# Input projection, attention and output projection as one stream of weight chunks

## What was changed

The input projection is cut by groups of heads, in 11 panels: the stick-breaking heads' q, k and v first, then half of the dilated heads, the banded heads, and the other dilated half (panels of 512 columns, one of 256). The attention has no stage of its own any more: a head's steps stand in front of weight chunks, the transposes of q and k of one head with the scores of the head before (`burst`) in front of one chunk, the transposes or sums of the weights of an older head with an older head's product with v (`second_burst`) in front of the next. The schedule (`BURST`) begins with chunk 19 of the 116 and puts a head every 3, 2.5, 2 or about 1.9 chunks. The output projection takes one group's rows at a time, for all four column panels, and adds each partial panel to `x` with the group's norm factor. The raw `x` is transposed by column panels and its norm factor is applied after the projection, when results leave PSUM; this holds for the norm of the feed-forward too, whose transposes stand between the last output panels. Per-head norm factors are applied when q and k are staged. Of the input projection's 24 ada chunks 16 stay, from chunk 20 on; all later ones move up by one panel, and the last eight stand in the MLA projection. There, the context's tokens are multiplied by 384 and 128 columns of the two panels. Everything in the first block is written out, without loops. Loads of the small vectors move from SyncE's queue to GpSimd's.

```diff
+CTX_COLS = {1: (Q_RANK - 448, 2 * 448 - Q_RANK), 2: (0, Q_RANK + KV_RANK + ROPE - 2 * 448)}
...
+TILE_B, TILE_C1, TILE_A, TILE_C2 = range(4)
+TILE_W = [1536, 1536, 768, 1536]
+IN_PANELS = [(TILE_B, 0, BQ, W), (TILE_B, W, BK, W), (TILE_B, 2 * W, BV, W),
+             (TILE_C1, 0, CQ, W), (TILE_C1, W, CK, W), (TILE_C1, 2 * W, CV, W),
+             (TILE_A, W, AK, W // 2), (TILE_A, 0, AQ, W),
+             (TILE_C2, 0, CQ + W, W), (TILE_C2, W, CK + W, W), (TILE_C2, 2 * W, CV + W, W)]
...
+IN_AT = [sum(in_chunks(q) for q in range(p)) for p in range(len(IN_PANELS) + 1)]
+GROUP_B, GROUP_A, GROUP_C = range(3)
+GROUPS = [(4, 4), (0, 4), (8, 8)]
+OUT_PANELS = [(g, n) for g in (GROUP_B, GROUP_A, GROUP_C) for n in range(D // W)]
+OUT_AT = [IN_AT[-1] + sum(GROUPS[g][1] // CK_T for g, _ in OUT_PANELS[:q]) for q in range(len(OUT_PANELS) + 1)]
...
+KIND = "b" * 8 + "c" * 8 + "a" * 8 + "c" * 8
+S_BEHIND, U_BEHIND, V_BEHIND, M_BEHIND = 1, 3, 4, 5
+N_BURSTS = HEADS + M_BEHIND
+BURST = ([19 + 3 * k for k in range(8)] + [43 + 5 * k // 2 for k in range(8)] + [63 + 2 * k for k in range(8)]
+         + [79 + 23 * k // 12 for k in range(N_BURSTS - 24)])
...
+FIRST_ADA = [20 + 3 * m for m in range(2 * CH)]
+FIRST_ADA_TURNS = [47, 72]
+GROUP_MEAN_AT = [BURST[12] + 1, BURST[28] + 1, BURST[36] + 1]
+X_TURN_AT = [OUT_AT[8 + n + 1] + 1 for n in range(D // W - 1)]
...
+MLA_IN_ORDER = turn_order(MLA_PANELS * CH, [2 * CH + 2 * m for m in range(CH)])
...
+        def turn_x(pe, norm, n):
+
+            for m in range(PAIR):
+                g = PAIR * n + m
+                if g >= TURN_BANKS:
+                    pe.wait_ge(x_lo_done, norm * CH + g - TURN_BANKS + 1)
+                for k in range(CK_T):
+                    kt = g * CK_T + k
+                    for i in range(TT):
+                        mm = pe.transpose(ps[:, 4 + g % TURN_BANKS, (k * TT + i) * P:(k * TT + i + 1) * P],
+                                          xres[:, i, kt * P:(kt + 1) * P], ident)
+                mm.then_inc(x_turned, 1)
+
+        def x_gain(norm, kt):
+            return col(V_FFN, kt) if norm else attn_col[:, kt:kt + 1]
...
+            for j in range(RING, N_FIRST):
+                load_first(j)
+                if j == 2 * CH:
+                    sp.wait_ge(bias_stored, 2 * 16)
+                    for p in range(0, P, SHIFTS):
+                        sp.dma_start(bias[p:p + SHIFTS, :, :],
+                                     bass.AP(bias_rows.tensor, P - 1 - p, [[3 * P - 1, SHIFTS], [3 * P * SHIFTS, N_TAB], [1, SEQ]]))\
...
+            def take_in(p):
+
+                tile, to, _, width = IN_PANELS[p]
+                banks = ps[:, PAIR * first_half(p):PAIR * first_half(p) + TT, :]
+                act.wait_ge(chunks_used, used(first_at(IN_AT[p + 1])))
+                for i in range(TT):
+                    ins = act.activation(proj[tile][:, i, to:to + width], banks[:, i, 0:width], ACT.Identity,
+                                         scale=x_stats(0)[2][:, i:i + 1])
+                ins.then_inc(proj_taken, 1)
+                if p in HSS_OF:
+                    w = HSS_OF[p][1] * HD
+                    act.wait_ge(proj_taken, p + 1)
+                    for i in range(TT):
+                        ins = act.activation(banks[:, i, 0:w], banks[:, i, 0:w], ACT.Square, scale=x_stats(0)[2][:, i:i + 1])
+                    ins.then_inc(heads_squared, 1)
+
...
+            def head_sums(p):
+
+                h0, n = HSS_OF[p]
+                dve.wait_ge(heads_squared, NORM_BEFORE[p] + 1)
+                v = ps[:, PAIR * first_half(p):PAIR * first_half(p) + TT, 0:n * HD].rearrange("p t (h e) -> p t h e", e=HD)
+                dve.reduce_sum(hss[:, :, h0:h0 + n], v, AX_X).then_inc(heads_summed, 1)
...
+            def add_out(q):
+
+                g, n = OUT_PANELS[q]
+                half = first_half(len(IN_PANELS) + q)
+                dve.wait_ge(mix_root, g + 1)
+                dve.wait_ge(chunks_used, used(first_at(OUT_AT[q + 1])))
                 for i in range(TT):
...
+            def burst(b):
+
+                if mix_pair(b) is not None:
+                    turn_mix(mix_pair(b))
+                elif b < HEADS and b > M_BEHIND + 1:
+                    pe.wait_ge(mix_lo_done, mix_pair(b - 1) + 1)
+                if b < HEADS:
+                    turn_qk(heads[b])
+                if headed(b, S_BEHIND, "abc"):
+                    scores(headed(b, S_BEHIND, "abc"))
+
+            def second_burst(b):
+
+                if headed(b, U_BEHIND, "ac"):
+                    soft_turn(headed(b, U_BEHIND, "ac"))
+                if headed(b, U_BEHIND, "b"):
+                    stick_sum(headed(b, U_BEHIND, "b"))
+                if headed(b, V_BEHIND, "abc"):
+                    head_out(headed(b, V_BEHIND, "abc"))
...
+            pe.wait_ge(attn_loaded, 32)
+            pe.transpose(ps[:, 0, 0:KT], attn_rows[:, :], ident[0:KT, 0:KT]).then_inc(attn_turned, 1)
+            pe.wait_ge(x_loaded[0], 16)
+            turn_x(pe, 0, 0)
+            for c in range(N_FIRST):
+                if c in (1, 3):
+                    pe.wait_ge(x_loaded[(c + 1) // 2], 16)
+                    turn_x(pe, 0, (c + 1) // 2)
+                if c == RING:
+                    pe.wait_ge(x_loaded[3], 16)
+                    turn_x(pe, 0, 3)
+                    pe.wait_ge(attn_ready, 1)
+                    turn_vectors()
...
+                for b in bursts_at(c - 1):
+                    second_burst(b)
+                for b in bursts_at(c):
+                    burst(b)
...
+                    n = X_TURN_AT.index(c)
+                    pe.wait_ge(attn_added, 8 + n + 1)
+                    if n == 0:
+                        pe.wait_ge(mix_lo_done, HEADS // 2)
+                        pe.wait_ge(pt_ready, N_SOFT)
+                        pe.wait_ge(out_taken, HEADS)
+                    turn_x(pe, 1, n)
+                for p in range(len(IN_PANELS)):
+                    if IN_AT[p] <= c < IN_AT[p + 1]:
+                        if c == IN_AT[p]:
+                            banks_free(p)
+                        in_chunk(p, c - IN_AT[p])
+                for q in range(len(OUT_PANELS)):
+                    if OUT_AT[q] <= c < OUT_AT[q + 1]:
+                        if c == OUT_AT[q]:
+                            banks_free(len(IN_PANELS) + q)
+                        out_chunk(q, c - OUT_AT[q])
...
-                ctx_too = [(TT + i, 2 + 2 * n + i) for i in range(TT)] if n in (1, 2) else []
-                panel_by_tokens(pe, C_MLA + p * CH, 0, PLAIN_ORDER, 0, k4_hi, k4_lo, pair(p % 2) + ctx_too, W_IN,
-                                before=lambda j: mla_ahead(p, j))
+                ctx_too = [(TT + i, 2 + 2 * n + i, *CTX_COLS[n]) for i in range(TT)] if n in CTX_COLS else []
+                panel_by_tokens(pe, C_MLA, 0, MLA_IN_ORDER, p * CH, k4_hi, k4_lo, pair(p % 2) + ctx_too, W_IN,
+                                before=lambda j: mla_ahead(p, j - p * CH))
...
-                act.activation(ustage[:, which, :, :], ps[:, 2 * which:2 * which + 2, :], ACT.Copy).then_inc(u_staged[which], 1)
...
+                    ins = act.activation(ustage[:, which, i, :], ps[:, 2 * which + i, :], ACT.Identity, scale=x_stats(1)[2][:, i:i + 1])
```

More of the change, by code:

```diff
@@ L44 @@
 SHIFT_BUFS = 4
+SMALL = 4
 FREE = 1
@@ L128, in place, with mla_at, first_at, bursts_at @@
     return order.index((False, j)) if (False, j) in order else len(order)
+def mla_at(p, j):
+    return place(MLA_IN_ORDER, p * CH + j)
+MLA_ADA_TURN = (4, 5)
+def first_at(j):
+    return place(FIRST_ORDER, j)
+def bursts_at(c):
+    return [b for b in range(N_BURSTS) if BURST[b] == c]
+def mix_pair(b):
+    j, odd = divmod(b - M_BEHIND - 1, 2)
+    return j if j >= 0 and not odd else None
+def mix_tile(j):
+    return {0: 4, 1: 8, 2: 0, 3: 12}[j // 4] + j % 4
+MIX_NEEDED = [[mix_tile(j) for j in range(KT)].index(kt) + 1 for kt in range(KT)]
 VEC_TILES = 6
@@ L285, in two_block_kernel @@
         h_lo = pl("h_lo", [P, KT, SEQ], F32R)
-        proj = pl("proj", [P, TT, IN_W])
+        proj = [pl(f"proj_{n}", [P, TT, TILE_W[n]]) for n in range(4)]
         bias = pl("bias", [P, N_TAB, SEQ])
+        mix_b_hi = pl("mix_b_hi", [P, 4, SEQ], F32R)
+        mix_b_lo = pl("mix_b_lo", [P, 4, SEQ], F32R)
+        stage_at = pl.at
         stage = pl("stage", [P, PAIR, TT, 2, HD])
@@ L306, in two_block_kernel @@
         ext = pl("ext", [HEADS_C, 2, 384])
[L307 to L314, removed]
+        attn_rows = pl("attn_rows", [KT, P])
+        assert pl.at <= region + 56 * KIB
+        pl = at(62)
+        b_z = pl("b_z", [P, PAIR, PAIR, 3 * P])
+        b_w = pl("b_w", [P, PAIR, PAIR, 3 * P])
+        assert pl.at <= region + 74 * KIB
+        mix_hi, mix_lo = [None] * KT, [None] * KT
+        for kt0, kib in ((8, 32), (0, 44), (12, 52)):
+            pl = at(kib)
+            for half, tiles in (("hi", mix_hi), ("lo", mix_lo)):
+                v = pl(f"mix_{half}{kt0}", [P, 4, SEQ], F32R)
```

(184 more changed lines are left out.)

822 lines of the change are left out of this document (437 added, 385 removed).

## What the kernel has to compute

```python
h = rmsnorm(x, attn_norm[l])
proj = jnp.einsum('bsd,de->bse', h, w_in[l])          # 2048 -> 5376
aq, ak, av, bq, bk, bv, cq, ck, cv = jnp.split(proj, offsets, axis=-1)
out_a, _ = banded_attention(rmsnorm(heads(aq, N_HEADS_A), a_q_gain[l]),
                            rmsnorm(heads(ak, N_KV_A), a_k_gain[l]),
                            heads(av, N_KV_A), bias_a, WINDOW_A - 1, sinks=a_sinks[l])     # 8 heads of 64
out_b = stick_breaking_attention(heads(bq, N_HEADS_B), heads(bk, N_HEADS_B), heads(bv, N_HEADS_B))  # 8
out_c = dilated_attention(rmsnorm(heads(cq, N_HEADS_C), c_q_gain[l]),
                          rmsnorm(heads(ck, N_HEADS_C), c_k_gain[l]),
                          heads(cv, N_HEADS_C), table_c)                                   # 16
g = mix_out_gain[l]
ya = rmsnorm(out_a.reshape(b_, s_, A_Q), g[:A_Q])
yb = rmsnorm(out_b.reshape(b_, s_, B_W), g[A_Q:A_Q + B_W])
yc = rmsnorm(out_c.reshape(b_, s_, C_W), g[A_Q + B_W:])
mix = jnp.concatenate([ya, yb, yc], axis=-1).astype(x.dtype)
x = x + jnp.einsum('bse,ed->bsd', mix, w_out[l])      # 2048 -> 2048
h = rmsnorm(x, ffn_norm[l])
u = causal_dwconv(jnp.einsum('bsd,df->bsf', h, w_up[l]), conv_w[l], conv_b[l])
```

## The kernel as it stood

| | us |
|---|---|
| median of 3 runs | 2546.51 (2543.93 to 2547.01) |
| the profiled execution | 2546.89, span 2545.1 |
| TensorE busy over the span | 2406.7 (95%) |
| VectorE busy over the span | 1675.7 (66%) |
| ScalarE busy over the span | 1061.8 (42%) |
| output projection, 431 to 526 us: TensorE busy | 94.48 |
| MLA projection, 2000 to 2160 us: TensorE busy | 147.43 |

### Profiler output for the unedited kernel

How to read it: one execution, slowest core, us unless ns; L and a number is a source line. 1 busy time by engine, 2 the same in 40 slices (tenths; PEclk the granted TensorE clock), 3 DMA queues, 4 the chain that set the end, 5 groups by cost and what they waited for, 6 DMA issues and landing times.

```text
span 2545.1 us, 33903 instructions
## 1 busy us (share of the span) xinstructions
PE 2406.7 (95%) x11316; PEld 2014.4 (79%) x11316; DVE 1675.7 (66%) x2395; ACT 1061.8 (42%) x1667; POOL 70.6 (3%) x110
## 2 busy tenths in 40 slices
PE   7799999989999999999998999999899799999998
PEld 6699777877887877777876888888788688889976
DVE  6477665558778778677775766658677643556644
ACT  5466564445555554533343222222321443444333
POOL 1011210000000000000000000000000000000000
PEclk9899856999999999999998999999999899999999
DMA  6977500646666666577772644545565243512244
GB/s 219 211 235 230 168 1 1 197 150 227 201 225 226 202 224 225 184 267 247 244 241 95 197 148 161 164 148 192 191 197 191 87 132 102 157 58 74 72 133 138
DMA packets 226794, 430.35 MB, mean 169 GB/s; under 512 B 13791, under 2 KB 61143, under 8 KB 225144
## 3 DMA queue, kind: packets, MB, share of 16 engines
q1 hardware_dynamic: 223704, 419.00, 51.4%
q10 hardware_dynamic: 2688, 9.83, 1.1%
q0 software_dynamic: 288, 0.11, 0.0%
HBM read 426.16 MB, written 2.72 MB: 169 GB/s over the span
## 4 chain that ended last, share of the span: by engine, by line
PE 65%; issue 18%; DVE 7%; DMA 6%; ACT 3%; SPq 1%; DVEq 0%; POOL 0%; ACTq 0%; POOLq 0%
PE ps L508 48%; PE ps L518 9%; DMA raw<-in_w_down 3%; DVE lo L456 2%; DVE ada_acc L485 2%; ACT hi L452 1%; PE ps L539 1%; DMA raw<-in_w_in 1%; DVE ustage L1405 1%; PE ps L1878 1%; PE ps L613 1%; PE ps L1752 1%; DMA raw<-in_ada_w 1%; PE ps L1740 1%; PE ps L1751 1%
## 5 line engine op out<-in xcount | busy, mean ns | idle before, releaser
L452 ACT ACTIVATE hi<-raw 128x1024 fp32r<-128x1024 f32 x616 | 647.6, 1059 | 1162.5 <-PE ps L508 623.7
L456 DVE TENSOR_TENSOR lo<-raw,hi 128x1024 fp32r<-128x1024 f32 x616 | 744.6, 1223 | 548.3 <-ACT hi L452 545.6
L508 PE MATMUL ps<-hi,h_hi 128*128 128x512 f32 (+1 forms) x1472 | 578.0, 393 | 29.3 <-DVE lo L456 25.8
L508 PE MATMUL ps<-lo,h_hi 128*128 128x512 f32 (+1 forms) x1472 | 572.2, 389 | 0.0
L508 PE MATMUL ps<-hi,h_lo 128*128 128x512 f32 (+1 forms) x1472 | 572.2, 389 | 0.0
L485 DVE SCALAR_TENSOR_TENSOR ada_acc<-raw,csil,ada_acc 128x512 f32<-128x512 f32 x720 | 491.1, 747 | 2.4 <-DMA raw<-in_ada_w 1.9
L508 PEld LDWEIGHTS ps<-hi,h_hi 128*128 128x128 f32 x1472 | 278.8, 189 | 89.1 <-DVE lo L456 33.4
L508 PEld LDWEIGHTS ps<-hi,h_lo 128*128 128x128 f32 x1472 | 278.6, 189 | 54.1
L508 PEld LDWEIGHTS ps<-lo,h_hi 128*128 128x128 f32 x1472 | 278.8, 189 | 51.5
L508 PE MATMUL ps<-hi,g_hi 128*128 128x512 f32 x352 | 141.1, 401 | 3.9 <-DVE lo L456 3.8
L508 PE MATMUL ps<-hi,g_lo 128*128 128x512 f32 x352 | 139.3, 396 | 0.0
(11 more groups left out here) (281 smaller groups left out, 3136.9 us busy)
## 6 DMA issues: line engine op xcount, KB each, us to landing
raw<-in_ada_w SPq DMA_DIRECT2D x192, 512.0 KB, 4.3
raw<-in_w_up SPq DMA_DIRECT2D x176, 512.0 KB, 4.5
raw<-in_w_down SPq DMA_DIRECT2D x88, 512.0 KB, 5.1
raw<-in_w_in SPq DMA_DIRECT2D x96, 448.0 KB, 4.4
raw<-in_pool_w_in SPq DMA_DIRECT2D x64, 512.0 KB, 4.0
raw<-in_mla_w_in SPq DMA_DIRECT2D x56, 448.0 KB, 3.5
raw<-in_w_out SPq DMA_DIRECT2D x32, 512.0 KB, 4.8
raw<-in_pool_w_out SPq DMA_DIRECT2D x32, 512.0 KB, 4.7
```

The lines of the kernel that those rows point to most:

```text
L452: act.activation(hi[:, slot, :, :], raw[:, slot, :, :], ACT.Copy).then_inc(hi_split, 1 + ada)
L456: dve.tensor_tensor(lo[:, slot, :, :], raw[:, slot, :, :], hi[:, slot, :, :].bitcast(F32), ALU.subtract).then_inc(lo_split, 1)
L508: mm = pe.matmul(ps[:, bank, 0:width], a[:, kt0 + k, tok * P:(tok + 1) * P], w[:, slot, k, 0:width], start=first and k == 0 and s == 0, st ...
```

## Measured

The edit saved 2.7% of the run time.

| | before | after |
|---|---|---|
| median, us | 2546.76 (2543.93 to 2551.73) | 2477.70 (2475.26 to 2484.52) |
| ratio | | 0.9731, 95% interval 0.9707 to 0.9756 |
| span of the profiled execution, us | 2545.1 | 2473.5 |
| first weight matmul, us | 26.36 | 12.50 |
| transposes that follow the first two up panels, start, us | 565.88 | 506.78 |

The change takes 69 us off, by 2.7% (interval 2.4 to 2.9%). By equal landmarks of the two traces, the span's 71.6 us divide so: 59.1 in the first block up to the up-projection, 16.8 in the MLA projection, and 1.0 and 3.3 us the other way, between these two and behind the last.

The account below looks back on a forecast made before the run. TensorE was taken to bound the first block, at two clock speeds. From 2546.5 us: -75 attention, -9 start, -6 before the up-projection, -9 MLA projection, +15 waits and evictions, giving 2462.5; predicted 2462 us, range 2430 to 2502.

Parts of the forecast that it names:

- TensorE's clock in the attention: Attention stage, 139 us: slow because TensorE's granted clock is 0.56; between weight chunks the full clock was expected to hold.
- 64 us for 32 heads: Attention heads between weight chunks: each costs about half of 4.01 us, so 32 cost about 64 us.
- 15 us for waits between engines: First block, mainly chunks 20 to 65: TensorE waits through engines' orders of work, plus extra up-projection evictions; +15 us in all.
- 75 for attention: Attention: the heads cost about 64 us where the stage took 139, so -75 us.
- The start: Before the first weight matmul, at 26.4 us behind a norm of all of x: taking x by panels gives -9 us.
- The stall behind the bias load: TensorE's stall behind the bias load in the first block: claimed to stay, with no gain counted.
- The feed-forward norm: Between output and up-projection, 18 us of which TensorE works 12: -6 us.
- The MLA projection: 192 context matmuls narrowed by 64 and 320 columns: up to 17 us, half taken for possible weight-load bounds, -9 us.
- What the prediction feared most: Float32 bursts pull the clock down around them: some 50 chunks double, +140, halved head cost lost, +64, about 2665 us; slower 0.03.

## Afterwards

### Why the prediction was right, and which terms were off

The prediction was 2462 us (2430 to 2502), faster; 2477.7 us was measured. The direction and the main mechanism held. The gain was 69 us instead of 84, because the heads and their waits cost more between the chunks than the prediction allowed; two stretches that went better by chance hid a part of that in the two profiled executions.

**Main cause: TensorE's clock in the attention.** The prediction said that the attention stage, 139 us long, was slow because TensorE ran at the lower of its two levels, and that the same work between weight chunks would run at the upper one. The traces show it: the granted clock was 0.56 over the stage before (0.50 in most of it), and is 0.98 to 1.00 while the softmax heads run after; the second part of a head's scores went from 0.85 to 0.43 us. That the clock, and not the overlap, makes this, is shown by a run that leaves the order alone: with 12 weight-like matmuls added to each softmax head of the old stage and 8 to each stick-breaking head, the clock stood at 1.00 from the beginning, and the stage took 165.9 us, 27 more, where the 352 matmuls would have added some 150 us at the lower level (an estimate from 0.43 us for each of those that ran there). With six added, a softmax head even took less (3.61 us for 4.01). Nor was there much to fill: TensorE was busy for 129 of the 139 us of the old stage. Net of its waits this gave about 40 of the 69 us (worked out below).

The profile's busy time doesn't tell the two levels apart: in 360 to 400 us TensorE was busy for 40.00 of 40 us at 0.50, and with the six matmuls per softmax head for 39.82 of 40 at 1.00. What stood on the engine before the clock fell was small float32 work (transposes and matmuls of 64 to 256 columns) alone, from 291 us on, with no weight matmul between. But float32 as such doesn't keep the clock down, nor does the lack of weight matmuls: near the end of the same stage it rose again, with float32 matmuls of 384, 128 and 64 columns alone, from 412 us on.

```profile
344.00:410.00 66.00, 65.09 (x244) 48.87 (x243) 41.50 (x136) 29.40 (x100) 6.87 (x26) 0.50 0.00 0
410.00:424.00 14.00, 13.59 (x61) 10.40 (x61) 5.99 (x15) 7.16 (x16) 1.01 (x1) 0.75 0.00 0
424.00:431.00 7.00, 3.04 (x28) 2.93 (x28) 4.30 (x13) 1.45 (x4) 0.70 (x1) 0.98 0.00 0
```

(Length, busy time of TensorE's matmuls and weight loads, VectorE, ScalarE and GpSimd, granted clock, DMA share, GB/s.) The Trainium skill, "TensorE: Matmul & The Clock Gate", section "What's actually happening", has the gate follow how busy TensorE has been lately, with busy as the 2.4 GHz state; the stretch at 40.00 of 40 us and 0.50 disagrees, if busy is what the profile calls busy, and the measurement decides. What kind of work on TensorE counts was not tried one by one.

**The terms that failed: 64 us for 32 heads, and 15 us for waits between engines.** The first block gained 59 us where the prediction had 75 (the sum of 75 for attention, 9 for the start and 6 for the feed-forward norm, less 15). Some 2 of the 59 are the start, some 9 the feed-forward norm and 7 the stall behind the bias load (all three below). So by difference the attention with its waits gave about 40 us, where the prediction had 60 (75 less 15).

First, a head costs more than half of 4.01 us. Two chunks and the two parts of a softmax head took 7.83 us (365.93 to 373.76), and two chunks need 5.58 (11.15 for four without heads between them): 2.25 us for a head, 54 for 24. Second, and most, the stick-breaking heads. From chunk 25 to the transposes in front of chunk 47 the kernel took 102.7 us; its 22 chunks need 61 (22 x 2.79), so 41 us went to these heads and what they wait for. Together that is 95 us, an estimate, where the prediction had 79 (64 and 15); the few us more that the difference asks for were not traced.

In the stick-breaking heads, ScalarE makes Abs, Exp and Ln for every pair of heads, with table loads between, then splits the next chunk, then VectorE takes a whole ada chunk before it finishes the pair, and TensorE waits for that with the pair's sum, and with the next chunk behind it: 13.4 us in four waits. The clock fell there too, to 0.92 over the stretch. With Ln left out, so that eight of nine table loads go, the stretch took 14.1 us less (8.3 of them waiting, the rest work at a clock of 0.98); with the ada chunks moved behind it, 13.4 less. So the cost came from a serial chain through ScalarE and VectorE, which busy shares don't show. The prediction named VectorE as nearly as loaded as TensorE there; it was busy for 62.8 us of 105, and TensorE for 91.6. ScalarE's part of the chain was not in the prediction at all. The Trainium skill, "ScalarE: Activation LUTs", section "What ACT_TABLE_LOAD costs", gives about 1283 ns for a table load; the trace agrees, with a mean of 1283 ns.

**The start: 9 us forecast, about 2 kept.** The first weight matmul came 13.9 us earlier (12.50 for 26.36 us). But the first chunks then waited for transposes of x and for the square sums that ScalarE makes between its splits: seven chunks of 512 columns were through at 44.7 us. Before, 13 chunks of 448 took from 26.4 to 60.0 us, so the eight with as many columns were through at about 47 us.

**The stall behind the bias load: forecast as unchanged, 7 us shorter, by chance as far as the runs show.** TensorE waited there for 19.2 us in the profiled execution before and for 11.8 in the one after:

```profile
PE ps L508 <- DVE lo L456: 19.2, 1, 19.2
```

```profile
PE ps L630 <- DVE lo L544: 11.8, 1, 11.8
```

But in two runs that changed the kernel before only behind this place the wait was 12.9 and 17.2 us, and in three that changed the new kernel only behind it 10.8, 17.1 and 18.5. What moves it was not tried.

**The feed-forward norm: 6 us forecast, about 9 measured.** Before, 18.1 us passed from the last output panel to the third up chunk, of which two chunks are 5.6; after, the first up chunk follows the last output chunk at once, and the four groups of transposes cost 0.87 us each.

**The MLA projection: 9 us forecast, 16.8 measured.** The prediction took half of the 17 us that it gave the narrowed context matmuls by their columns. It had 384 and 128 columns left, as the text on the change has; the trace has 96 matmuls of 384 and 96 of 192, so 64 and 256 are saved, and the columns alone give 14 us (96 x 320 x 0.204 / 448). With the full 448 columns put back, the stage took 11.6 us longer (139.2 for 127.5), so the narrowing is worth 11.6 of these 14. The prediction counted none of the other 5. Of them 2.2 were a wait of TensorE that is gone: by the code, a panel waited for the copy of the turned gate rows, and this gate work left the stage. Another 2.4 are luck: the stage's first 12 matmuls took 4.85 us before, at the lower clock, and 2.72 after (and the transposes behind them 1.19 and 0.87); the matmuls took 2.72 too with six matmuls added to each softmax head of the old attention, and 4.85 in the changed kernel with its first ada chunks moved, though neither edit touches this stage.

**What the prediction feared most did not happen.** The clock stayed up around the bursts (0.98 to 1.00); below 0.95 it was only where TensorE waited or had just waited, as at the bias load (0.74 in 80 to 100 us) and in the stick-breaking heads (0.92).

### What to carry to other kernels

Read the granted clock beside the busy time: an engine that is busy all the time in a stage may still run at half its clock, and then mixing that stage's small work among large matmuls can nearly halve its cost (here from 4.01 to 2.25 us for a softmax head), even where nothing was idle. When work is put between the chunks of a stream, count the serial chain of one step through every engine, in the order in which each engine takes it, and not the engines' busy shares; a table load or a long side job in front of one step stalls the whole stream. Compare a stall in every run at hand before an edit gets the credit for it: the one behind the bias load went between 10.8 and 18.5 us in runs of the new order alone. And look at the end of the block, not only at the stretch that was mended: moving the ada chunks won 13 us where they left and lost as much where they went.

### What the runs showed of the hardware that was not expected

Added matmuls can make work faster: six more 128x512 matmuls took a softmax head of the old stage from 4.01 to 3.61 us, as the granted clock went from 0.50 to 1.00. Two more in front of each stick-breaking head's scores left it at 0.50 (in 300 to 320 us); with four it stayed at 1.00 (in 280 to 320 us). And without any added, float32 matmuls of 384 columns and less brought it back at the end of the old stage (0.50 up to 410 us, 0.98 from 424). How the clock decides between them stays open.
